# Gates of a hybrid mixer on one core: Tanh with folded affine terms replaced by Sigmoid

## The diff under test

The query gates, forget gates and output gates of the mixer, written before as Tanh of half the argument with the affine terms of a sigmoid folded in elsewhere, are now Sigmoid. A query gate is one pass of ScalarE instead of two (Tanh, then Identity). A forget gate stays at three passes, with other scale and bias. The output gate's product takes the norm weight in, and the later product has one factor less. Three small VectorE operations of the setup go.

```diff
--- before.py
+++ after.py
@@ -135,7 +135,7 @@
         sink_less = sb("sink_less", [P, HQ])
         small = sb("small", [P, 256])
         ident = sb("ident", [P, P])
-        ones, eps, half_one = sb("ones", [P, 1]), sb("eps", [P, 1]), sb("half_one", [P, 1])
+        ones, eps = sb("ones", [P, 1]), sb("eps", [P, 1])
 
         stats = sb("stats", [P, 4, 8, TT])
         MS0, MS1, MST, ROOT_Y, R_Y, MSX, ROOT_X, R_X = range(8)
@@ -184,7 +184,7 @@
         GP, GQ = {1: TMP, 2: GP2, 3: TMP}, {1: SQ, 2: GQ2}
 
         lbm, lbs = small[:, 0:8], small[:, 8:16]
-        lb, reach, middle = small[:, 16:24], small[:, 24:32], small[:, 40:48]
+        lb, lb1 = small[:, 16:24], small[:, 24:32]
 
         hgn = vecs[:, 4 * NH:NV]
 
@@ -209,7 +209,6 @@
         vchain, pchain = sem("vchain"), sem("pchain")
         wide_ready, wide_sig, wide_taken = (sem(n) for n in ("wide_ready", "wide_sig", "wide_taken"))
         proj_taken, proj_sig, decay_done = sem("proj_taken"), sem("proj_sig"), sem("decay_done")
-        query_tanh = sem("query_tanh")
         keys_grown, keys_mixed = sem("keys_grown"), sem("keys_mixed")
         base_ready, gated, tree_ready = sem("base_ready"), sem("gated"), sem("tree_ready")
         scores_ready, scores_masked, scores_copied = sem("scores_ready"), sem("scores_masked"), sem("scores_copied")
@@ -660,16 +659,12 @@
             def head_sigmoid(n):
                 h, t = MIXU[n][1:]
                 act.wait_ge(unit_used, MIX + n + 1)
-                if t == 0:
-                    q = Qh[:, h % 2, :]
-                    nc.scalar.activation(q, ps[bank_of(n)][:, :], ACT.Tanh, scale=0.5).then_inc(query_tanh, 1)
-                    act.wait_ge(query_tanh, h + 1)
-                    nc.scalar.activation(q, q, ACT.Identity, bias=half_one[:, :], scale=0.5).then_inc(proj_sig, 1)
-                else:
+                nc.scalar.activation(Qh[:, h % 2, :] if t == 0 else Fg[:, h % 2, t - 1, :], ps[bank_of(n)][:, :],
+                                     ACT.Sigmoid).then_inc(proj_sig, 1)
+                if t:
                     f, at = Fg[:, h % 2, t - 1, :], 4 * (t - 1) + h
-                    nc.scalar.activation(f, ps[bank_of(n)][:, :], ACT.Tanh, scale=0.5).then_inc(proj_sig, 1)
                     act.wait_ge(proj_sig, 3 * h + t + 1)
-                    nc.scalar.activation(f, f, ACT.Identity, bias=middle[:, at:at + 1], scale=reach[:, at:at + 1]).then_inc(decay_done, 1)
+                    nc.scalar.activation(f, f, ACT.Identity, bias=lb[:, at:at + 1], scale=lb1[:, at:at + 1]).then_inc(decay_done, 1)
                     act.wait_ge(decay_done, 4 * h + 2 * t - 1)
                     if h >= 2:
                         act.wait_ge(pv_done, h - 1)
@@ -692,7 +687,7 @@
                     act.wait_ge(out_gate_ready, h)
                 else:
                     act.wait_ge(squared, square_count("a", 1))
-                nc.scalar.activation(SQX[:, 0, :], ps[bank_of(n)][:, :], ACT.Tanh, scale=0.5).then_inc(out_gate_sig, 1)
+                nc.scalar.activation(SQX[:, 0, :], ps[bank_of(n)][:, :], ACT.Sigmoid).then_inc(out_gate_sig, 1)
 
             def copy_scores(h, g):
 
@@ -1324,7 +1319,6 @@
 
             nc.vector.memset(ones[:, :], 1.0)
             nc.vector.memset(eps[:, :], EPS)
-            nc.vector.memset(half_one[:, :], 0.5)
             nc.vector.memset(SQ[0:1, 0, 0:P], 1.0).then_inc(set_up, 1)
             dve.wait_ge(vecs_turned, 1)
             nc.vector.tensor_copy(vecs[:, :], ps[4][:, 0:NV]).then_inc(vecs_taken, 1)
@@ -1349,9 +1343,7 @@
             step(nc.vector.reciprocal(lbs, lbs))
             step(nc.vector.tensor_tensor(lb.rearrange("p (d h) -> p d h", d=2), lbr[:, :, 0, :],
                                          lbs.rearrange("p (d h) -> p d h", d=2), ALU.mult))
-            nc.vector.tensor_scalar(reach, lb, -0.5, 0.5, ALU.mult, ALU.add)
-            nc.vector.tensor_scalar(hgn, hgn, 0.5, None, ALU.mult)
-            step(nc.vector.tensor_scalar(middle, lb, 0.5, 0.5, ALU.mult, ALU.add))
+            step(nc.vector.tensor_scalar(lb1, lb, -1.0, 1.0, ALU.mult, ALU.add))
             ffn(0, FFN1)
 
             scale_y(1, 0, 1)
@@ -1477,8 +1469,8 @@
                 dve.wait_ge(out_gate_sig, h + 1)
                 if h == 1:
                     dve.wait_ge(pv_done, 3)
-                nc.vector.scalar_tensor_tensor(out=HG[h], in0=SQX[:, 0, :], scalar=1.0, in1=ps[bank_of(n)][:, :],
-                                               op0=ALU.add, op1=ALU.mult).then_inc(out_gate_ready, 1)
+                nc.vector.scalar_tensor_tensor(out=HG[h], in0=ps[bank_of(n)][:, :], scalar=hgn, in1=SQX[:, 0, :],
+                                               op0=ALU.mult, op1=ALU.mult).then_inc(out_gate_ready, 1)
 
             def by_pair(x):
                 return x.rearrange("p (j s) -> p j s", s=HKV)
@@ -1561,7 +1553,7 @@
 
                 dve.wait_ge(turned_o, h + 1)
                 t = turned_bank("o", h)[:, :]
-                nc.vector.scalar_tensor_tensor(out=t, in0=t, scalar=hgn, in1=HG[h], op0=ALU.mult, op1=ALU.mult).then_inc(o_gated, 1)
+                nc.vector.tensor_tensor(t, t, HG[h], ALU.mult).then_inc(o_gated, 1)
 
             def low_o(h):
```

## What the kernel has to compute

```python
q, k, v, hq, hf_fwd, hf_bwd, hi, hg = jnp.split(u @ w_in, cuts, axis=-1)
att = rmsnorm(windowed_gqa_sink(q, k, v, attn_sink), attn_out_norm)    # softmax: exp per head and block
qh = jax.nn.sigmoid(heads(hq))
vh = jax.nn.silu(heads(hi))
f = lb + (1.0 - lb) * jax.nn.sigmoid(f_logit)                          # per direction; keys are 1 - f
o = rmsnorm(o_fwd + o_bwd, hg_out_norm) * jax.nn.silu(heads(hg))
return jnp.concatenate([att, hgo], axis=-1) @ w_out
```

## Where the time went without the edit

| what | value |
|---|---|
| time, median of 3 | 1053.07 us (1052.82 to 1054.45) |
| profiled execution | 1053.07 us, span 1051.3 us |
| TensorE matmul | 1033.8 us busy (98%) |
| VectorE | 426.8 us (41%) |
| ScalarE | 342.8 us (33%) |
| GpSimd | 450.2 us (43%) |
| granted TensorE clock | full in all 40 slices |
| table loads on ScalarE | 11 |

### Profiler output for the unedited kernel

One profiled execution on the slowest core, in us unless ns is written; L12 is line 12 of the kernel. 1 busy time (PEld: TensorE's weight loads), 2 busy tenths in 40 slices (PEclk: granted clock), 3 DMA queues, 4 the chain that ended last, 5 costly groups with the idle time before them and its releaser, 6 DMA issues.

```text
span 1051.3 us, 13352 instructions
## 1 busy us (share of the span) xinstructions
PE 1033.8 (98%) x5075; PEld 867.8 (83%) x5075; DVE 426.8 (41%) x627; ACT 342.8 (33%) x526; POOL 450.2 (43%) x299
## 2 busy tenths in 40 slices
PE   6999999999999999999999999999999999999997
PEld 5988888888888878878888888898888888888886
DVE  5443343434001071265768685554343443410103
ACT  6322222222212264522645455542222222222311
POOL 3444444444444345864334133234444444444440
PEclk9999999999999999999999999999999999999999
DMA  7333332333433343322110113133333332333312
GB/s 223 100 100 100 97 94 88 100 100 101 137 94 90 99 121 109 89 74 67 41 41 21 41 60 121 31 90 108 93 100 100 99 97 84 99 100 121 100 41 80
DMA packets 136300, 96.00 MB, mean 91 GB/s; under 512 B 11442, under 2 KB 120387, under 8 KB 136260
## 3 DMA queue, kind: packets, MB, share of 16 engines
q1 hardware_dynamic: 136080, 95.43, 30.5%
q10 hardware_dynamic: 180, 0.02, 0.0%
HBM read 93.34 MB, written 2.10 MB: 91 GB/s over the span
## 4 chain that ended last, share of the span: by engine, by line
PE 94%; DVE 4%; ACT 1%; issue 1%; DMA 1%; ACTq 0%; DVEq 0%
PE ps L838 19%; PE ps L840 19%; PE ps L839 19%; PE ps L846 9%; PE ps L847 9%; PE ps L845 9%; PE ps L1004 2%; PE ps L1120 1%; PE ps L1097 1%; PE ps L1038 1%; PE ps L863 1%; PE ps L1015 1%; PE ps L1107 1%; DVE YB L1291 1%; DMA vec_rows<-hgrn_out_norm 1%
## 5 line engine op out<-in xcount | busy, mean ns | idle before, releaser
L415 POOL TENSOR_TENSOR WL<-raw,WH 128x1024 fp32r<-128x1024 f32 x132 | 317.1, 2403 | 423.3 <-ACT WH L494 423.3
L838 PE MATMUL ps<-XH,WH 128*128 128x512 f32 (+1 forms) x944 | 364.5, 386 | 0.1
L840 PE MATMUL ps<-XH,WL 128*128 128x512 f32 (+1 forms) x944 | 354.6, 376 | 0.0
L839 PE MATMUL ps<-XL,WH 128*128 128x512 f32 (+1 forms) x944 | 354.3, 375 | 0.0
L494 ACT ACTIVATE WH<-raw 128x1024 fp32r<-128x1024 f32 x162 | 170.9, 1056 | 324.2 <-PE ps L840 171.5
L838 PEld LDWEIGHTS ps<-XH,WH 128*128 128x128 f32 x944 | 178.3, 189 | 34.5 <-issue 1.7
L839 PEld LDWEIGHTS ps<-XL,WH 128*128 128x128 f32 x944 | 178.3, 189 | 34.2 <-issue 1.2
L840 PEld LDWEIGHTS ps<-XH,WL 128*128 128x128 f32 x944 | 178.1, 189 | 32.2
L845 PE MATMUL ps<-WH,hh 128*128 128x512 f32 x352 | 137.1, 390 | 0.0
L847 PE MATMUL ps<-WL,hh 128*128 128x512 f32 x352 | 137.0, 389 | 0.0
L846 PE MATMUL ps<-WH,hl 128*128 128x512 f32 x352 | 136.9, 389 | 0.0
(11 more groups left out here) (168 smaller groups left out, 853.7 us busy)
## 6 DMA issues: line engine op xcount, KB each, us to landing
raw<-ffn_w_gate SPq DMA_DIRECT2D x44, 512.0 KB, 4.0
raw<-ffn_w_up SPq DMA_DIRECT2D x44, 512.0 KB, 3.9
raw<-ffn_w_down SPq DMA_DIRECT2D x44, 512.0 KB, 3.8
raw<-w_in SPq DMA_DIRECT2D x22, 512.0 KB, 3.9
raw<-w_out SPq DMA_DIRECT2D x8, 512.0 KB, 3.4
X<-x SPq DMA_DIRECT2D x4, 512.0 KB, 6.6
raw<-w_in SPq DMA_DIRECT2D x8, 256.0 KB, 3.5
out<-X SPq DMA_DIRECT2D x8, 256.0 KB, 2.0
```

What stands on the lines that cost most here:

```text
L415: pool.tensor_tensor(low, raw[:, s, :], high.bitcast(fp32), ALU.subtract).then_inc(lo_done, 1)
L838: nc.tensor.matmul(dst, WH[:, s, w], xh, start=first, stop=False)
L839: nc.tensor.matmul(dst, WH[:, s, w], xl, start=False, stop=False)
L840: return nc.tensor.matmul(dst, WL[:, s, w], xh, start=False, stop=last)
```

## Forecast, written ahead of the run

The prediction took TensorE to bound the kernel, with ScalarE time costing only where TensorE waits for it. Its terms, 1.3 + 0.3 + 0.6 = 2.2 us on 1053.07, gave 1055.3 us, between 1053.1 and 1058.5.

## Timing with the edit

New time over old: 1.0061, so slower.

The kernel became slower: 1060.4 us (median of 6, 1057.66 to 1060.91) against 1053.49 us, a ratio of 1.0061 (95% interval 1.0048 to 1.0074), so 6.9 us. The profiled execution has a span of 1059.3 us against 1051.3 us, 8.0 us more. The first view of the kernel after answers to the earlier trace rows: the chain by engine, then busy times and granted clock in three stretches (start and end, length, PE, PEld, DVE, ACT, POOL, PEclk, DMA share, GB/s).

The account below looks back on a forecast made before the run.

Parts of the forecast that it names:

- the 23.1 us: ScalarE, nine projection units followed by more Exp: two table loads each, 18 x 1.283 us, most falling into idle time.
- The tight forget gate: Forget gate at 510.44, ScalarE back to back: a load ahead delays it by 1.3 us; score matmul already waits 0.62 us.
- the allowance: Last beats, where VectorE is busiest: 0.6 us allowed for smaller waits.
- the second forget gate: Behind the unit of 521.65: two loads make the next exponential end near 527.8, TensorE transposes it at 527.59; 0.3 us.
- The other side: Beats absorb even the tight load, saved query passes pay the rest: 1053.2 us; no change within 0.2% had chance 0.42.
- The saved query passes: Four Identity passes over the query gates removed from ScalarE, 2.9 us in all.

## Review

### Why the prediction was wrong

The forecast was 2.2 us more: 1.3 us at the first forget gate among the Exp passes, 0.3 us at the second, and 0.6 us for all other waits. Measured were 6.9 us.

**The mechanism was right: the loads.** The forecast said that Sigmoid and Exp share no table, that nine gates stand between Exp passes and that this adds 18 loads of 1.283 us. The trace after has 29 loads where 11 were, each of 1283 ns. The Trainium skill, "ScalarE: Activation LUTs", section "Table sets: the hidden batching unit", lists tanh in both the exp set and the sigmoid set; the traces agree, as no Tanh has a load in front of it and each Sigmoid behind an Exp has one. With Tanh put back in the nine late gates the kernel took 1054.0 us, a ratio of 1.0 to the kernel before. That edit also puts back the factors in the products of these gates. They are not the cause of the largest wait: with Sigmoid in the first forget gate alone, and every output gate's product as before, TensorE waited the same 2.04 us.

**Most of the 23.1 us was hidden, as forecast.** ScalarE was idle for two thirds of the time, and of 23 us of loads 6.9 us reached the end, with the falls of the clock included. A load costs what TensorE waits for what stands behind it. With the same 18 loads but two projection quarters of TensorE moved ahead of the product that waited, the kernel took 1058.17 us instead of 1060.4 us, and in the trace the 3.0 us of that place were gone.

**The tight forget gate: the wait was right, its price was half.** The forecast said that a load ahead of the first forget gate, where ScalarE works back to back, delays the score matmul by 1.3 us. The wait grew by 1.43 us, from 0.62 to 2.05 us. Left out was what happens to the clock of the idle engine: behind the wait TensorE ran for 3.4 us at 1.2 GHz, and the place cost 3.0 us in the trace. With Sigmoid in this gate alone the place cost 3.0 us in the trace as well; the kernel took 1057.21 us, 3.6 us over the kernel before by the medians, and one execution of six took 1054.35 us. This is the first failed step: a delay of TensorE was priced at its own length. The Trainium skill, "TensorE: Matmul & The Clock Gate", section "HAM oscillation — how this bites in real kernels", prices time at the low clock at half its duration; the trace agrees nearly, as 3.4 us at half clock added 1.56 us here and 1.69 us at the second fall.

**The last beats: the allowance was mis-sized.** The forecast put 0.6 us on all small waits in the last beats, because VectorE is busiest there, and held that the exponentials have 2 to 3 us to spare. That slack is TensorE's projection work, and the last three beats have none. Behind the last output gate stand a score copy, a weight tile and the second load, and then the Exp that TensorE transposes. The kernel before already showed what can be hidden there: ScalarE was idle for 0.48 us ahead of that Exp, and it ended 0.53 us before TensorE took it. Two loads of 1.28 us less these 1.01 us leave 1.56 us. With Sigmoid in this gate alone the wait was 1.58 us, the clock did not fall, and the kernel took 1.6 us more. In the changed kernel the wait was 1.87 us, another 3.4 us at half clock followed, and the place cost 3.2 us. This is the second failed step: a row of beats was judged by the slack of the beats before.

**The rest was near.** For the second forget gate 0.3 us were forecast (the times it was read from, 527.8 and 527.59, give 0.2 us), and 0.43 us of wait for the Exp came, with 0.31 us for VectorE's product behind it. One later wait for VectorE grew from 0.24 to 0.75 us, which was within the 0.6 us allowed. With only the first and the last gate back on Tanh the kernel took 1055.44 us, so the seven others cost 1.8 us together, 1.4 us in the trace. The parts measured by themselves, 3.6, 1.6 and 1.8 us, make 7.0 us beside the 6.9 us of the whole, but this is in part luck: with the last gate alone the clock did not fall, in the whole it does, and each of the three is known to about 1 us only.

**The other side did not come.** The forecast's strongest rival was that the beats take up even the tight load and the time stays at 1053.2 us. No execution was below 1057.5 us. The saved query passes gave nothing back: with the three early query gates still one pass shorter the kernel took 1054.0 us, and the fourth is one of the nine gates with loads.

The cause of the 6.9 us is thus shown: 18 table loads between Exp and Sigmoid, for which TensorE waits longer, and two falls of its clock behind the two longest waits. In the profiled execution, 8.0 us longer than before, the waits around the nine gates grew by 4.2 us in all, 1.43 us at the first place and 1.87 us at the last being the most of it, and the two falls added 3.2 us; 0.3 us lie ahead of all gates and 0.2 us far behind them. The single times agree: where the clock holds the kernel took 1057.7 us, 4.2 us over the kernel before, and where it falls 3.1 us more.

### What to carry to other kernels

Before a function is exchanged for its plain form, look at which neighbours it has on ScalarE: a form that shares the table of its neighbours can be worth an extra pass. Price a delayed instruction by the wait of the bounding engine in that very beat: added time, less ScalarE's idle time ahead of the instruction, less the time between its end and its use. Look for beats without filler work, since their slack is not that of the others. Where a tuned kernel keeps TensorE without gaps, a new wait of about 2 us can cost nearly as much again by the clock, as it did here in 20 of 27 executions.

### What the runs showed of the hardware that was not expected

- After waits of 2.05, 2.04, 1.87 and 1.87 us in a stream that kept TensorE busy, the granted clock was half for 3.4 us; after waits of 0.67 and 1.58 us it stayed full. Whether the length of the wait alone decides is not shown: in 7 of 27 executions of the same kernel the clock holds, and their waits were not traced.
- The same kernel takes 1057.5 to 1058.1 us where the clock holds (7 of 27 executions) and 1060.3 to 1062.4 us where it falls.
- A switch of tables cost ScalarE 1.30 us from the end of the instruction before it to the start of the next one (631.29 to 632.59), with no further pause.
